# Placing attention's pieces only between the gate and up products of the feed-forward layers

## The diff under test

`attention_slots` gives each beat a weight, by which the steps are spread. A down group had the weight of its 7 or 8 products; now it has none. All steps of a pass then fall on the beats of gate and up products of the window's thirds, and the 16 beats of down products of each third have none. The order of the steps, their number and their content stay, and so does everything outside the windows.

```diff
@@ -382,7 +382,7 @@
     products = []
     for _, _, T in WINDOWS[n]:
         nch = THIRDS[T][1] - THIRDS[T][0]
-        products += [8] * (4 * nch) + [nch] * 16
+        products += [8] * (4 * nch) + [0] * 16
     beats, done, k = [], 0, 0
     for x in products:
         done += x
         own = []
         while k < len(sums) and (k + 1) * sum(products) <= done * len(sums):
             own.append(k)
             k += 1
         beats.append(own)
```

## The program it belongs to

```python
def swiglu_ffn(x, w_gu, w_down):
    g, u = jnp.split(x @ w_gu, 2, axis=-1)
    return (jax.nn.silu(g) * u) @ w_down
...
h = h + 0.5 * swiglu_ffn(rms_norm(h, ffn1_norm[i]), ffn1_w_gu[i], ffn1_w_down[i])
u = rms_norm(h, mix_norm[i])
qa, ka, va, qb, kb, vb = jnp.split(u @ w_in[i], split_points, axis=-1)
...
# A: 8 heads, own chunk of 64 and the 8 chunks before it; B: 8 query heads on 2 kv heads, 2 chunks before it
ya = chunk_band_attention(qa, ka, va, A_PREV_CHUNKS, a_bias, None)
yb = chunk_band_attention(qb, kb, vb, B_PREV_CHUNKS, b_alibi, sinks)
ga, gb = jnp.split(jax.nn.sigmoid(u @ w_gate[i]), 2, axis=-1)
merged = ga * (ya @ w_proj_a[i]) + gb * (yb @ w_proj_b[i])
h = h + merged @ w_out[i]
h = h + 0.5 * swiglu_ffn(rms_norm(h, ffn2_norm[i]), ffn2_w_gu[i], ffn2_w_down[i])
h = h + jax.nn.sigmoid(rms_norm(h, ple_norm[i]) @ w_ple_gate[i]) * (p[i] @ w_ple_proj[i])
```

## Baseline

| | before |
|---|---|
| median of 3 runs | 2834.75 us (2834.01 to 2834.78) |
| the profiled execution: its time, span of its slowest core (2) | 2845.7 us, 2844.7 us |
| granted TensorE clock of the cores | 0.994 to 0.999 of full speed |
| DVE busy | 1568.5 us (55%) |
| ACT busy | 1318.5 us (46%) |
| POOL busy | 541.9 us (19%) |
| score products (L1072), all pieces | 752 in 208 pieces |

### Its profile

The page is one execution under the profiler, slowest core; times in us unless marked ns, Lnnn a source line. Parts: engine busy times, 40 slices in busy tenths (PEclk is TensorE's granted clock), DMA queues, the critical chain, the costliest instruction groups (busy, mean ns, idle before and its releaser), DMA issues.

```text
span 2844.7 us, 49671 instructions; the slowest of 8 cores (2829.7 to 2844.7 us)
## 1 busy us (share of the span) xinstructions
PE 2828.1 (99%) x14384; PEld 1278.1 (45%) x14384; DVE 1568.5 (55%) x2565; ACT 1318.5 (46%) x2126; POOL 541.9 (19%) x502
## 2 busy tenths in 40 slices
PE   9999999999999999999999999999999999999999
PEld 3444454444544444444445444444444444444444
DVE  4346646653566556665663545566565355637456
ACT  3122365743766552443347665343334667434224
POOL 0022100332032331410010032141011123221002
PEclk9999999999999999999999999999999999999999
DMA  9983743465296767444442222534443221225443
GB/s 209 242 168 103 175 104 104 122 144 127 75 199 139 170 162 197 137 133 137 153 126 82 60 60 67 195 117 134 145 143 106 75 61 60 67 75 179 140 142 118
DMA packets 101614, 366.59 MB, mean 129 GB/s; under 512 B 11760, under 2 KB 11760, under 8 KB 101104
## 3 DMA queue, kind: packets, MB, share of 16 engines
q1 hardware_dynamic: 79648, 284.75, 31.9%
q0 software_dynamic: 21712, 78.65, 15.2%
HBM read 325.61 MB, written 91.75 MB: 147 GB/s over the span
## 4 chain that ended last, share of the span: by engine, by line
PE 95%; ACT 1%; issue 1%; DVE 1%; DMA 1%; POOL 0%; SPq 0%; ACTq 0%; DVEq 0%; POOLq 0%
PE ps L920 22%; PE ps L943 19%; PE ps L1130 7%; PE ps L1046 6%; PE ps L1153 4%; PE ps L1138 3%; PE ps L1172 3%; PE ps L987 3%; PE ps L994 3%; PE ps L1011 3%; PE ps L1006 3%; PE ps L999 3%; PE ps L973 2%; PE ps L980 2%; PE ps L1058 2%; PE ps L1072 2%
## 5 line engine op out<-in xcount | busy, mean ns | idle before, releaser
L920 PE MATMUL ps<-sb_xn,sb_ring 128*128 128x512 bf16 x3008 | 677.0, 380 | 1.9 <-DVE sb_xn L1480 1.1
L943 PE MATMUL ps<-sb_act,sb_ring 128*128 128x512 bf16 x2532 | 565.1, 380 | 0.0
L920 PEld LDWEIGHTS ps<-sb_xn,sb_ring 128*128 128x128 bf16 x3008 | 282.1, 98 | 354.1 <-issue 32.9
L1650 DVE SCALAR_TENSOR_TENSOR sb_h<-ps,sb_h 128x512 f32<-128x512 f32 x384 | 261.0, 689 | 251.9 <-PE ps L943 251.4
L943 PEld LDWEIGHTS ps<-sb_act,sb_ring 128*128 128x128 bf16 x2532 | 241.9, 98 | 295.6 <-issue 11.8
L727 POOL TENSOR_TENSOR sb_rstd<-sb_rstd,sb_P 128x512 f32<-128x512 f32 x144 | 189.5, 1327 | 629.8 <-ACT sb_P L1227 627.5
L1416 ACT ACTIVATE sb_P<-ps 128x1024 bf16<-128x1024 f32 (+1 forms) x208 | 207.2, 996 | 215.4 <-PE ps L1072 210.8
L1130 PE MATMUL ps<-sb_xn,sb_ring 128*128 128x512 bf16 x1024 | 232.4, 380 | 0.0
L1046 PE MATMUL ps<-sb_xn,sb_ring 128*128 128x512 bf16 x832 | 195.9, 379 | 0.0
L1480 DVE SCALAR_TENSOR_TENSOR sb_xn<-sb_h,sb_gains,sb_rstd 128x512 bf16<-128x512 f32 x231 | 174.3, 780 | 28.6 <-ACT sb_rstd L1248 28.6
L1731 DVE SCALAR_TENSOR_TENSOR sb_tt<-sb_th,ps 128x512 f32<-128x512 f32 x128 | 87.7, 687 | 155.8 <-PE ps L1138 139.0
(11 more groups left out here) (126 smaller groups left out, 4022.2 us busy)
## 6 DMA issues: line engine op xcount, KB each, us to landing
sb_ring<-wb SPq DMA_DIRECT2D x379, 512.0 KB, 3.9
wb<-sb_ring SPq DMA_DIRECT2D x143, 512.0 KB, 6.2
sb_ring<-w POOLq DMA_DIRECT2D x99, 512.0 KB, 9.6
out<-sb_h POOLq DMA_DIRECT2D x24, 512.0 KB, 3.8
sb_h<-x SPq DMA_DIRECT2D x16, 512.0 KB, 16.8
sb_h<-x POOLq DMA_DIRECT2D x16, 512.0 KB, 7.8
out<-sb_h POOLq DMA_DIRECT2D x14, 256.0 KB, 2.3
sb_ring<-p POOLq DMA_DIRECT2D x4, 512.0 KB, 6.5
```

Source lines behind the costliest of these rows:

```text
L920: mm = pe.matmul(b, lhsT=r[:, e, k, :], rhs=xn[n % 2][:, k, slab(s)], start=(k == 0), stop=(k == 7))
L943: mm = pe.matmul(b, lhsT=r[:, m % 2, c, :], rhs=act_b[:, 2 * c + s, :], start=(c == 0), stop=(c == nch - 1), skip_group_check=(d < ahead))
L1650: dve.scalar_tensor_tensor(out=h[n % 2][:, m, slab(s)], in0=ps[banks[d % len(banks)]], scalar=0.25 if plain else 0.5, in1=h[n % 2][:, m, s ...
```

## Measured

Change in run time: +0.88%.

The changed kernel is slower: 2857.4 and 2860.7 us against 2834 us, so 23 and 27 us more; the ratio is 1.0088, with a 95% interval of 1.0071 to 1.0105, which is 25 us. Cores 4 to 7 of the kernel before had that clock too (2829.7 to 2832.2 us), so the traces are compared on core 6, where the span went from 2831.3 to 2856.1 us, 24.8 us more.

A forecast was written before the change was run, and what follows sets the result against it. TensorE was taken to bound the kernel, busy 2828.1 of 2844.7 us. Long rounds (19 us) and double steps (3 us), taken as 20 us for overlapping stalls, gave 2855 us, range 2839 to 2876.

The forecast's parts named there:

- The mechanism: Attention windows: ScalarE's serial round with a denominator, 5.6 us, exceeds TensorE's about 5 us; one pair of score banks; TensorE waits.
- The count of rounds: Passes 0, 2 and 3: some 8 rounds each that a denominator makes too long for TensorE, 19 us in all.
- The price of a wait: Passes 0, 2 and 3: each round with a denominator costs TensorE 0.6 to 1.3 us, taken as about 0.8 us.
- The double steps: Pass 3: four beats with two steps each, adding about 0.7 us apiece, 3 us.
- Pass 1: Pass 1's window, 59 steps in 88 beats: free beats, so no cost.
- The other side: Windows: sigmoids' one-group slack absorbs the queue, TensorE never waits, shorter tail before mixing wins a microsecond: 2833 us; faster 0.04, same 0.10.
- The discount of 2 us for stalls that overlap: Sum over the windows: some stalls will overlap, so 20 us was taken for the terms of 19 and 3 us.

## Review

### Why the prediction was right, and what in it was mis-sized

**The main cause.** Moved onto every gate and up beat, the pieces of attention make TensorE wait for ScalarE. The scores have one pair of PSUM banks; ScalarE empties them in strict order between its other work, and on a beat of gate products that other work is a denominator (its logarithm and exponential, 1.2 us) and the sigmoid (1.9 us) ahead of the next exponential. Where that happened, TensorE's round from one gate beat's scores to the next took 5.4 to 5.9 us, of which its sixteen products and two pieces filled 4.6 to 5.4; right behind another wait it took 6.2 to 6.3 us, of which they filled 5.6 to 5.8. The changed kernel has 24 waits of the scores for the exponentials, 16.2 us, where the kernel before had one of 0.7 us. With the denominators' activations cut to 32 columns four waits were left and the kernel took 2842.5 us instead of 2857.4 to 2860.7; with the sigmoids cut to 128 columns two were left and it took 2837.2; with the whole computation and as many pieces in a pass's gate and up beats, but nearly all denominators on up beats, ten were left and it took 2845.9. The kernel before takes 2834.0, and 2832.0 with the same cut of the denominators.

**Direction and size.** I had said 2855 us, slower by 20; it is 2857.4 and 2860.7, slower by 25 (ratio 1.0088, 1.0071 to 1.0105). The mechanism was the one forecast, and it came where it was forecast: of the 24.8 us that the span of the compared core grew, 24.5 are in the four windows. That the sum came so near is in part luck: its terms were off in both directions, as follows.

**The count of rounds.** I had counted, in each of passes 0, 2 and 3, some 8 rounds that a denominator makes too long for TensorE. By the trace it was 7, 7 and 7, each with its wait on the gate beat after the denominator's. Some 24 rounds at 0.8 us made my 19 us; 21 at about 1.0 us are 21.

**The price of a wait was mis-sized.** I took 0.8 us. The windows of passes 0 and 2 grew by 7.2 and 7.1 us for seven waits each, 1.0 us a wait. The recorded idle time is 0.64 and 0.69 us a wait on average. On top of it come about 0.1 us before the recorded gap and, in pass 0, 0.24 to 0.40 us in the step behind it, 0.29 on average (core 5). One step of pass 0 took 1.33 us in the kernel before and 1.57 us behind a wait; with the denominators on up beats, where it doesn't wait, it took 1.34. Here it is before (core 7) and after (core 5):

```profile
573.68 0.40 PE L1072 MATMUL ps<-sb_Q,sb_K 64*128 64x256 bf16 x6
574.02 0.30 PE L1092 MATMUL ps<-sb_P,sb_V 128*64 128x256 bf16 x2
...
575.02 1.25 PE L943 MATMUL ps<-sb_act,sb_ring 128*128 128x512 bf16 x5
```

```profile
560.22 0.50 PE L1072 MATMUL ps<-sb_Q,sb_K 64*128 64x256 bf16 x6 [0.55 <-ACT sb_P L1416]
560.79 0.30 PE L1092 MATMUL ps<-sb_P,sb_V 128*64 128x256 bf16 x2
...
561.79 1.04 PE L920 MATMUL ps<-sb_xn,sb_ring 128*128 128x512 bf16 x4
```

From the scores to the weighting it is 0.34 us before and 0.57 after. The Trainium skill, in "TensorE: Matmul & The Clock Gate", section "Step-by-step: what each phase is for", says that matmuls in a stream cost about their columns each, while a single isolated one, which can't hide its drain (the time until its last column has passed through the array), costs more. The rows agree in direction: the scores' group is 0.50 us long behind a wait, 0.40 without one. No run separates this from other causes.

**The double steps were miscounted and mis-sized.** I took four in pass 3, at 0.7 us each. By the lists there are three, for 59 steps fall on 56 beats. The last of them has no scores in it and had no wait. The one on a gate beat had a recorded wait of 0.67 us and cost about 0.8 us. The one on an up beat waited 1.80 us, since its first exponential had to stand behind the sigmoid, and cost about 2 us. Together that is again the 3 us that I had taken, by luck. These are the TensorE and ScalarE rows around the one on the up beat:

```profile
2376.22 0.39 PE L1072 MATMUL ps<-sb_Q,sb_K 64*128 64x512 bf16 x2
2376.28 0.63 ACT L1284 ACTIVATE sb_th<-sb_th 128x512 f32<-128x512 f32 x1
2376.54 0.63 PE L1092 MATMUL ps<-sb_P,sb_V 128*64 128x384 bf16 x8
2377.28 0.63 ACT L1286 ACTIVATE sb_th<-sb_th 128x512 f32<-128x512 f32 x1 [0.37 <-ACT sb_th L1284]
2377.81 1.01 ACT L1416 ACTIVATE sb_P<-ps 128x1024 bf16<-128x1024 f32 x1
2378.96 0.50 PE L1072 MATMUL ps<-sb_Q,sb_K 64*128 64x512 bf16 x2 [1.80 <-ACT sb_P L1416]
```

ScalarE even idled for 0.37 us before L1286, with the scores already there, and did not take up the exponential: it works its list off in order. The Trainium skill says so in "TensorE: Matmul & The Clock Gate", section "Architectural detail: the array is 16× 32×32, not 1× 128×128" (the queues of ScalarE and VectorE are strictly first in, first out), and this trace agrees, with that 0.37 us.

**Pass 1.** I had forecast nothing, since pass 1 has beats to spare; its window is 1.4 us longer. In it TensorE once waited 1.24 us, at 943.67, for GpSimd's row sums, which the kernel before doesn't show (core 6):

```profile
940.17 0.53 POOL L712 DMA_DIRECT2D sb_ring<-w  x1 [4.27 <-DMA wb<-sb_ring]
940.72 0.68 POOL L756 TENSOR_TENSOR sb_tt<-sb_tt,sb_P 128x256 f32<-128x256 f32 x1
941.60 1.92 POOL L756 TENSOR_TENSOR sb_sq<-sb_tt,sb_P 128x768 bf16<-128x768 f32 x1 [0.20 <-POOL sb_tt L756]
```

GpSimd stood 4.27 us at the start of a weight transfer, until an earlier copy out of the ring had landed, and both sums of this pair came behind it in its list; what the first sum reads had been ready since about 938.0. With the same placement of pass 1's pieces, but denominators on up beats in the other passes, that stand was 2.54 us, the sums were done 0.7 us ahead of TensorE, and the window took as long as before. Why the copy landed later in the changed kernel stays open.

**The other side.** The case in which one group's slack takes up ScalarE's queue and TensorE never waits (2833 us) did not come: two gate groups have banks of their own, but scores have none to run ahead into. The discount of 2 us for stalls that overlap wasn't needed either: in pass 0 the recorded idle time (4.5 us), the 0.1 us ahead of each gap and the longer steps behind (2.1 us) add up to 7.1 us, the 7.2 by which the window grew.

### What to carry to other kernels

Before filling each gap of a full TensorE with pieces that a second engine has to serve, add up that engine's serial round from the release of a buffer to its next release, at the worst alignment and not on average: ScalarE was busy for 46% of this span, and the pieces still cost 25 us because in three of the four windows about one round in four was too long, by a recorded 0.55 to 1.0 us, and there was no second buffer. If the pieces have to be that dense, choose the phase: putting the long extra work behind the activation that frees the buffer, and not ahead of it, gave back 13 of those 25 us with the same work. Breaks in which the second engine isn't needed (here the down products) are where its queue runs empty, so leave some pieces there.

### What the runs showed of the hardware

A wait that TensorE sees costs more than the idle time recorded: 1.0 us a wait where 0.64 to 0.69 us was recorded. Even where the exponential ended 0.2 to 0.3 us ahead of the scores, with no idle time recorded, the step took longer: 1.69, 1.41 and 1.46 us in the kernel with short denominators, against 1.33.

ScalarE's activations of 512 columns are listed at 0.59 to 0.63 us, but three that depend on each other start 0.67 and 0.73 us apart, while an independent one starts 0.92 us after the start of an exponential listed at 1.02 us. Rounds should be summed by starts and not by durations.
